# Conditioning products and token routing reordered in a hybrid trunk step on one Trainium2 core

### What does this kernel compute?

```python
mod = SiLU(cond) @ w_ada[l] + b_ada[l]    # shift1, scale1, gate1, shift2, scale2, gate2; 6 * 1024 wide
h   = x * (1 + scale1) + shift1           # cond = c_ctx for context tokens, c for latent tokens
u   = h @ w_in[l]
...
def _moe(h, router, w_gate, w_up, w_down):      # layer 1: 640 tokens, 8 experts, two for each token
    logits = (xt @ router).astype(jnp.float32)
    top_v, top_i = lax.top_k(logits, TOP_K)
    probs = jax.nn.softmax(top_v, axis=-1)
    combine = jnp.einsum('nk,nke->ne', probs, jax.nn.one_hot(top_i, N_EXPERTS, dtype=jnp.float32))
    for e in range(N_EXPERTS):
        out = out + combine[:, e:e + 1] * _swiglu(xt, w_gate[e], w_up[e], w_down[e])
```

### Which lines change?

At the start, the conditioning vectors are loaded first, on a queue ahead of the weight blocks, and are turned and passed through SiLU on their own; the parameter rows of layer 0 move to the queue of SyncE. The first two groups of four early conditioning blocks are multiplied before the tokens are transposed, the other two after. Two blocks share TensorE in two column groups, and one product turns four blocks back. In the routing the router becomes the weights, in four column groups of 32 columns, and the tokens move; five products add the groups and turn the logits back. The ranks come from six products in place of 20 (and two counting products move ahead of the logits). VectorE's steps that need no logits go ahead of them, steps that do not depend on each other no longer wait for each other, and the scatter is released when the row numbers are there. The first expert's fetch is waited for in two parts. The conditioning vectors leave the parameter rows.

The removed lines of the start stand in the listing above; for it only the new lines are shown here, and eight columns of indentation are left out.

```diff
       ("sc_conv_w", 3 * J), ("gdn_conv_w", 9 * J)]
-    rows_b = [("conv_w", CONV_K * J), ("c", KD), ("c_ctx", KD)]
...
 cond = sb("cond", [P, KD, CG])
-group_sum = sb("group_sum", [P, 2])
...
 w_narrow = sb("w_narrow", [P, KD, 2 * LR + 3 * H])
-router = sb("router", [P, KD, NE])
+router = sb("router", [P, KD, CG])
...
+class EarlyModulations:
+    def __init__(self):
+        self.base, count = parts["ada"]
         self.groups = count // PER
+        self.kept, self.turned, self.added = (sem(f"early_{n}") for n in ("kept", "turned", "added"))
     def products(self, pe, g):
         if g >= 2:
+            pe.wait_ge(self.kept.sem, self.kept.at(g - 1))
             pe.wait_ge(self.added.sem, self.added.at(g - 1))
+        for first in range(0, PER, 2):
+            for i in (first, first + 1):
+                block_landed(pe, self.base + g * PER + i)
             for k in range(KD):
+                for i in (first, first + 1):
+                    w = ring_view((self.base + g * PER + i) % RING, KD)
+                    ins = nc.tensor.matmul(bank(g % 2)[i * CG:(i + 1) * CG, 0:P], cond[:, k, :], w[:, k, :],
+                                           start=(k == 0), stop=(k == KD - 1), skip_group_check=True)
+                    if k == KD - 1:
+                        ins.then_inc(ring_used.sem, ring_used.up())
     def keep(self, act, g):
         act.wait_ge(ring_used.sem, ring_used.at(self.base + (g + 1) * PER))
         if g >= 2:
             act.wait_ge(self.turned.sem, self.turned.at(g - 1))
+        nc.scalar.activation(ada_rows[:, g % 2, :], bank(g % 2)[:, 0:P], ACT.Copy)\
+            .then_inc(self.kept.sem, self.kept.up())
     def turn(self, pe, g):
         pe.wait_ge(self.kept.sem, self.kept.at(g + 1))
+        nc.tensor.matmul(bank(g % 2)[:, 256:256 + 2 * PER], ada_rows[:, g % 2, :],
+                         ident[:].rearrange("p (i c) -> p i c", c=CG)[:, :, 0:2], start=True, stop=True)\
+            .then_inc(self.turned.sem, self.turned.up())
     def add(self, dve, g):
+        i, m = ada_blocks[g * PER]
         dve.wait_ge(self.turned.sem, self.turned.at(g + 1))
         nc.vector.scalar_tensor_tensor(
+            out=mods[i][:, m:m + PER, :],
+            in0=bank(g % 2)[:, 256:256 + 2 * PER].rearrange("p (m s) -> p m s", s=2),
             scalar=1.0 if m // KD in (1, 4) else 0.0,
             in1=pa[:, i, m:m + PER].unsqueeze(2).to_broadcast([P, PER, 2]), op0=ALU.add, op1=ALU.add)\
             .then_inc(self.added.sem, self.added.up())
...
+def start():
+    stage_in, stage_in_odd = sem("stage_loaded"), sem("stage_of_odd_layers_loaded")
+    c_in = sem("start_c_loaded")
+    ident_built, memsets = sem("start_ident_built"), sem("start_memsets")
+    c_turned, cond_built = sem("start_c_turned"), sem("start_cond_built")
+    turned, copied = sem("start_turned"), sem("start_copied")
+    x_turned, x_kept = sem("x_turned"), sem("x_kept")
+    stage = wide[:, :, 0:P]
+    early = EarlyModulations()
+    def parameter_rows(l):
+        for rows, at, half in ((rows_a, at_a, 0), (rows_b, at_b, 1)):
+            for n, count in rows:
+                w = a[n][l]
+                if len(w.shape) == 2:
+                    w = w.rearrange("a b -> (a b)")
+                src = w.rearrange("(k p) -> k p", p=P)
+                yield stage[at[n]:at[n] + count, 2 * l + half, :], src
     with nc.Block() as block:
         @block.sync
         def _(sp):
+            sp.dma_start(c_rows[0:KD, :], a["c_ctx"].rearrange("(k p) -> k p", p=P)).then_inc(c_in.sem, c_in.up(16))
+            sp.dma_start(c_rows[KD:2 * KD, :], a["c"].rearrange("b (k p) -> (b k) p", p=P))\
+                .then_inc(c_in.sem, c_in.up(16))
+            for n in range(2):
+                load_block(sp, n)
+            for l in range(0, DEPTH, 2):
+                for dst, src in parameter_rows(l):
+                    sp.dma_start(dst, src).then_inc(stage_in.sem, stage_in.up(16))
+            for n in range(2, 8):
+                load_block(sp, n)
+            sp.dma_start(x_rows[0], a["x_prompt"][0]).then_inc(x_in.sem, x_in.up(16))
+            sp.dma_start(h[:].rearrange("p k t -> p (k t)")[:, D:TT * D].rearrange("p (t f) -> p t f", f=D),
+                         a["x_sample"][0].rearrange("(t p) f -> p t f", p=P)).then_inc(x_in.sem, x_in.up(16))
+            load_ahead(sp, "ada", 2)
         @block.gpsimd
         def _(pool):
+            nc.gpsimd.memset(ident[:], 0.0).then_inc(ident_built.sem, ident_built.up())
+            pool.wait_ge(ident_built.sem, ident_built.n)
+            nc.gpsimd.affine_select(out=ident[:], in_=ident[:], compare_op=ALU.not_equal, fill=1.0,
+                                    base=0, pattern=[[-1, P]], channel_multiplier=1)\
+                .then_inc(ident_built.sem, ident_built.up())
+            nc.gpsimd.memset(cond[:], 0.0).then_inc(memsets.sem, memsets.up())
+            nc.gpsimd.memset(w_lr[:], 0.0).then_inc(memsets.sem, memsets.up())
+            nc.gpsimd.memset(router[:], 0.0)
+            nc.gpsimd.memset(eps_col[:, 0:1], EPS)
+            nc.gpsimd.memset(eps_col[:, 1:2], 1e-6)
+            for l in range(1, DEPTH, 2):
+                for dst, src in parameter_rows(l):
+                    pool.dma_start(dst, src).then_inc(stage_in_odd.sem, stage_in_odd.up(16))
+            pool.wait_ge(memsets.sem, memsets.n)
+            load_small(pool, 0)
         @block.tensor
         def _(pe):
+            pe.wait_ge(ident_built.sem, ident_built.at(2))
+            pe.wait_ge(c_in.sem, c_in.at(c_in.n))
+            nc.tensor.transpose(psum[:, 1, 512:512 + 2 * KD], c_rows[:], ident[0:2 * KD, 0:2 * KD])\
+                .then_inc(c_turned.sem, c_turned.up())
+            pe.wait_ge(cond_built.sem, cond_built.at(2))
+            early.products(pe, 0)
+            pe.wait_ge(stage_in.sem, stage_in.at(stage_in.n))
+            pe.wait_ge(stage_in_odd.sem, stage_in_odd.at(stage_in_odd.n))
+            for l in range(DEPTH):
+                nc.tensor.transpose(psum[:, 1, (2 * l) * P:(2 * l) * P + n_a], stage[0:n_a, 2 * l, :],
+                                    ident[0:n_a, 0:n_a])
+                nc.tensor.transpose(psum[:, 1, (2 * l + 1) * P:(2 * l + 1) * P + n_b],
+                                    stage[0:n_b, 2 * l + 1, :], ident[0:n_b, 0:n_b])\
+                    .then_inc(turned.sem, turned.up())
+            early.turn(pe, 0)
+            early.products(pe, 1)
+            early.turn(pe, 1)
+            pe.wait_ge(x_in.sem, x_in.at(x_in.n))
+            for t in range(TT):
+                if t >= 2:
+                    pe.wait_ge(x_kept.sem, x_kept.at(t - 1))
+                for k in range(KD):
+                    ins = nc.tensor.transpose(psum[:, 2 + t % 2, k * P:(k + 1) * P],
+                                              x_rows[t][:, k * P:(k + 1) * P], ident[:])
+                ins.then_inc(x_turned.sem, x_turned.up())
+            for g in range(2, early.groups):
                 early.products(pe, g)
+                if g >= 3:
                     early.turn(pe, g - 1)
+            early.turn(pe, early.groups - 1)
         @block.scalar
         def _(act):
+            act.wait_ge(c_turned.sem, c_turned.at(1))
+            act.wait_ge(memsets.sem, memsets.at(1))
+            for s in range(2):
+                nc.scalar.activation(cond[:, :, s], psum[:, 1, 512 + s * KD:512 + (s + 1) * KD], ACT.Silu)\
+                    .then_inc(cond_built.sem, cond_built.up())
             for g in range(early.groups):
                 early.keep(act, g)
+            act.wait_ge(early.added.sem, early.added.at(early.groups))
+            act.wait_ge(x_kept.sem, x_kept.at(TT))
             for k in range(1, KD, 2):
                 for s, (t0, t1) in enumerate(SEQS):
                     nc.scalar.activation(h[:, k, t0:t1], x[:, k, t0:t1], ACT.Identity,
+                                         scale=mods[0][:, KD + k, s:s + 1], bias=mods[0][:, k, s:s + 1])
+        @block.vector
+        def _(dve):
+            dve.wait_ge(turned.sem, turned.at(DEPTH))
+            for l in range(DEPTH):
+                nc.vector.tensor_copy(pa[:, l, 0:n_a], psum[:, 1, 2 * l * P:2 * l * P + n_a])\
+                    .then_inc(copied.sem, copied.up())
+                nc.vector.tensor_copy(pb[:, l, 0:n_b],
+                                      psum[:, 1, (2 * l + 1) * P:(2 * l + 1) * P + n_b])\
+                    .then_inc(copied.sem, copied.up())
+            dve.wait_ge(copied.sem, copied.n)
+            early.add(dve, 0)
+            early.add(dve, 1)
+            for t in range(TT):
+                dve.wait_ge(x_turned.sem, x_turned.at(t + 1))
+                nc.vector.tensor_copy(x[:, :, t * P:(t + 1) * P],
+                                      psum[:, 2 + t % 2, :].rearrange("p (k n) -> p k n", n=P))\
+                    .then_inc(x_kept.sem, x_kept.up())
+            for g in range(2, early.groups):
+                early.add(dve, g)
```

(155 more changed lines are left out.)

36 lines of the change are left out of this document (3 added, 33 removed).

### What does the profiler show before the change?

One profiled execution on the slowest core, in us unless ns is written; L12 is line 12 of the kernel. 1 busy time (PEld: TensorE's weight loads), 2 busy tenths in 40 slices (PEclk: granted clock), 3 DMA queues, 4 the chain that ended last, 5 costly groups with the idle time before them and its releaser, 6 DMA issues. The chain is left out here.

```text
span 2753.6 us, 48130 instructions
## 1 busy us (share of the span) xinstructions
PE 2427.2 (88%) x20558; PEld 1995.3 (72%) x20559; DVE 947.5 (34%) x1682; ACT 716.0 (26%) x1156; POOL 285.9 (10%) x454
## 2 busy tenths in 40 slices
PE   5999678978899999979996799875999999999992
PEld 4555468877799999945555688765987444999992
DVE  1634236653422222227423466432121000322125
ACT  1142242243321122131412422332121000322124
POOL 3300001211300000100000122012011000111102
PEclk8999889999999999989998999977999999999996
DMA  6122140022322223132122300313664222877763
GB/s 224 54 54 61 58 154 7 3 71 85 100 83 86 62 71 99 47 85 54 54 61 74 124 7 3 93 31 136 206 205 131 78 87 67 286 261 269 234 239 119
DMA packets 209654, 290.45 MB, mean 105 GB/s; under 512 B 22226, under 2 KB 159796, under 8 KB 209459
## 3 DMA queue, kind: packets, MB, share of 16 engines
q1 hardware_dynamic: 191344, 264.80, 30.1%
q0 software_dynamic: 15520, 22.11, 2.4%
q10 hardware_dynamic: 2595, 0.63, 0.1%
HBM read 289.56 MB, written 29.36 MB: 116 GB/s over the span
## 5 line engine op out<-in xcount | busy, mean ns | idle before, releaser
L2622 PE MATMUL psum<-h_after,ring 128*128 128x128 f32 (+3 forms) x2816 | 484.3, 336 | 11.6 <-ACT h_after L2689 5.9
L2622 PEld LDWEIGHTS psum<-h_after,ring 128*128 128x128 f32 x2816 | 398.4, 196 | 97.5 <-issue 96.4
L2638 PE MATMUL psum<-u_closing,ring 128*128 128x128 f32 (+3 forms) x1408 | 236.6, 330 | 0.0
L787 PE MATMUL psum<-h_after,ring 128*128 128x512 f32 (+1 forms) x832 | 227.9, 436 | 7.6 <-PEq L613 7.6
L787 PE MATMUL psum<-h_first,ring 128*128 128x512 f32 (+1 forms) x832 | 228.0, 436 | 5.0 <-PEq L613 5.0
L2638 PEld LDWEIGHTS psum<-u_closing,ring 128*128 128x128 f32 x1408 | 193.6, 191 | 42.1 <-issue 41.9
L2770 DVE TENSOR_TENSOR u_closing<-work_closing,psum 128x640 f32<-128x640 f32 x88 | 72.2, 821 | 407.9 <-PE psum L2622 405.1
L787 PEld LDWEIGHTS psum<-h_after,ring 128*128 128x128 f32 x832 | 126.7, 192 | 108.5 <-issue 108.0
L787 PEld LDWEIGHTS psum<-h_first,ring 128*128 128x128 f32 x832 | 126.7, 192 | 105.9 <-issue 105.5
L2008 PE MATMUL psum<-ffn_trunk_high,ffn_weights_high 128*128 128x320 f32 x704 | 162.1, 311 | 10.1 <-DVE ffn_trunk_low L2411 10.0
L2696 ACT ACTIVATE work_closing<-psum 128x640 f32<-128x640 f32 x88 | 61.9, 703 | 385.8 <-PE psum L2622 385.8
(11 more groups left out here) (569 smaller groups left out, 3643.6 us busy)
## 6 DMA issues: line engine op xcount, KB each, us to landing
ring<-in_w_ada_dram SPq DMA_DIRECT2D x96, 512.0 KB, 4.6
ring<-in_moe_w_gate_dram SPq DMA_DIRECT2D x88, 512.0 KB, 4.3
ring<-in_moe_w_up_dram SPq DMA_DIRECT2D x88, 512.0 KB, 4.3
ring<-in_moe_w_down_dram SPq DMA_DIRECT2D x64, 704.0 KB, 5.6
ring<-in_w_in_dram SPq DMA_DIRECT2D x52, 512.0 KB, 3.8
ring<-in_ffn_w_gate_dram SPq DMA_DIRECT2D x22, 512.0 KB, 3.8
ring<-in_ffn_w_up_dram SPq DMA_DIRECT2D x22, 512.0 KB, 3.7
ring<-in_ffn_w_down_dram SPq DMA_DIRECT2D x16, 704.0 KB, 4.4
```

Of the source, the lines that this page charges most:

```text
L787: ins = nc.tensor.matmul(psum[0:m, n % 4, c0:c1], w[:, k, :], h[:, k, c0:c1], start=(k == 0), stop=(k == KD - 1))
L2622: ins = nc.tensor.matmul(psum[:, i % 4, c0:c1], w[:, k, :], h[:, k, c0:c1], start=(k == 0), stop=(k == KD - 1))
L2638: ins = nc.tensor.matmul(psum[:, m % 4, c0:c1], w[:, k, :], hidden[k][:, c0:c1], start=(k == 0), stop=(k == FT - 1))
```

### How fast was the old version?

| what | value |
|---|---|
| median of three runs | 2754.04 us |
| profiled execution | 2755.35 us |
| its span | 2753.6 us |
| TensorE busy | 2427.2 us (88%) |
| VectorE busy | 947.5 us (34%) |
| ScalarE busy | 716.0 us (26%) |
| GpSimd busy | 285.9 us (10%) |
| mean granted TensorE clock | 0.941 |

### What was expected?

Chains of short steps bound start and routing, with DMA engines the start's limit at 328 GB/s. Savings of 8 + 16.5 + 3.9 = 28.4 us take 2754.04 to about 2726 us, between 2717 and 2736.

### Did it help?

Faster: a run takes 0.84% less time than it did.

| what | before | after |
|---|---|---|
| median | 2760.81 us (6 runs) | 2734.43 us (6 runs) |
| lowest and highest run | 2753.97 and 2765.94 us | 2729.14 and 2741.31 us |
| profiled execution | 2755.35 us | 2741.31 us |
| its span | 2753.6 us | 2739.6 us |
| TensorE busy | 2427.2 us | 2422.4 us |

The ratio is 0.9916 (95% interval 0.9897 to 0.9935): 0.84% faster, some 23 us. Both kernels spread by about 12 us from run to run, and the two profiled executions differ by 14.0 us only, as the one after is the slowest of its six. So the two traces are read stage by stage. The marks are the first product of the first projection, of the routing, of the first expert, and of the final part.

A forecast was written before the change was run, and what follows sets the result against it.

The forecast's parts named there:

- the second term: Routing, first product to scatter: scatter starts about 19.5 us in, against 36.2, saving 16.5 us.
- The start: Before the first projection: 11 MB streams almost without a stop, last block near 37 us, projection near 45.5, 8 us saved.
- such a cost: At the start: parameters issued ahead of the blocks cost what the fetch and the earlier release give.
- The logits: In the routing: router as weights, 4.4 us at half clock; logits stand 7.5 us after the start, 9.7 saved.
- the strongest argument against the change: Routing and start: wide logits stay 17 us plus 3 turning back, parameters delay start; 2755 us (within 0.5%: 0.06).
- From the logits to the scatter: In the routing: ranks follow the logits 5 us later; scatter starts only about 19.5 us into the routing.
- The named wait: In the routing: the exponential waits behind ScalarE's five copies, split by the ranks, and VectorE waits for it.
- The fetch: At the first expert: waiting for two fetches of 1.3 us each instead of five saves 3.9 us.

### Why was the prediction wrong at the start and right in the main in the routing?

**What the change did.** It made the kernel 0.84% faster (ratio 0.9916, interval 0.9897 to 0.9935), against a forecast of 1.0%: 2754.04 us down to 2726, by 8 us at the start, 16.5 from the routing's first product to the scatter of the token rows, and 3.9 at the first expert's fetch. In the traces these three gave 0.5, 19.1 and 1.9, 21.5 us in place of 28.4. That the sum is not further off is in part luck: the second term came out 2.6 us too small, which hides a third of the miss at the start. The forecast also counted from a median of three runs; 19 later runs of the kernel before have a median of 2761.01. The gain is the routing's: from its first product to the first expert 62.74 us became 41.75. With the new start alone the kernel took as long as before (ratio 0.9999, interval 0.9985 to 1.0012).

**The start: the step that failed.** The prediction let the DMA engines stream 11 MB "almost without a stop", with the last conditioning block landing near 37 us and the first projection starting near 45.5; the wait of that block for a free slot was not in it. The block landed at 43.5, and the projection started at 53.13 (53.65 before). The bandwidth was there: up to 412 GB/s in the stretches between 21 and 33 us. But the ring has six slots, and a slot comes free when TensorE has used its block. The tokens landed at 28.02, and their turning kept TensorE until 34.9; only then were blocks 8 and 9 used, and blocks 14 and 15 asked for. The DMA engines ran at 105 and 111 GB/s from 33 to 39 us. With only these two blocks loaded into a free buffer, right behind the tokens, the projection started at 47.74. So the wait for the slots cost 5.4 us of the 8 that were forecast. Some 1.7 us of that goes with the clock: TensorE stood still from 39.5 to 43.53 us, the granted clock was 0.51 from 42 to 45, and the last pair of blocks took 3.63 us where a pair at full clock took 1.94. The other 2.2 us (47.74 against 45.5) are a second thing that the forecast left out. With the free buffer all was loaded by about 36 us, near the forecast 37, but TensorE had the tokens to turn (from 28.24 to 36.0) and eight blocks still to multiply behind them (to 41.9). What held the tokens until 28 us was not tried. One candidate is in the trace of the changed kernel: 14 issues of parameter rows stand on the queue of SyncE between the second block and the third, from 2.51 to 7.09 us, and from 6 to 9 us the DMA engines moved 78 GB/s; the prediction had named such a cost, among its risks.

**The logits: right, to 0.1 us.** Forecast was that eight moves of the tokens past the router, four column groups side by side, take 4.4 us at half clock, and that the logits stand after 7.5 us, 9.7 earlier. They took 4.50 us at a granted clock of 0.50, and stood after 7.62, 9.63 earlier. (The products in four groups that the forecast scaled from, 48 of 128 columns in 2.83 us, give 2.36 us at full and 4.7 at half clock, not 2.2 and 4.4; the measured time lies between.) In the first projection 640 columns past 128 columns of weights take 1.10 us (229.5 us of TensorE for 208 such moves, at a granted clock of 0.99), which by estimate would be 17.7 us for eight at half clock; the four groups did overlap nearly fourfold. The Trainium skill, "TensorEngine Tiling (Array Packing)", Overview, gives a speedup of up to four times for a small dimension of at most 32, here the columns of weights; the trace agrees, with 3.9. So the strongest argument against the change, logits of 17 us again that neither overlap nor leave half clock, failed on the overlap; half clock they did not leave. The logits are the largest part: with the old logits put back alone, the routing took 54.77 us in place of 41.75, so they are worth 13.0 of the 21 us.

**From the logits to the scatter: right way, too small.** Forecast was 12 us from the logits to the scatter (19.5 into the routing), with ScalarE's exponential behind its five copies as the last wait. It took 9.49 (17.11 into the routing, 19.06 saved in place of 16.5). The named wait is in the trace: the ranks were done at 1867.4 us, the exponential came at 1870.12, and VectorE stood for 4.51 us until it was done. What was mis-sized is the work between. With the old logits put back alone this stretch took 11.70 us, close to the forecast; the new logits themselves shorten it by 2.2 us, as the ranks start 2.34 us after the logits' copy and not 4.64. Behind the new logits TensorE turns the tokens at a granted clock of 1.00, behind the old ones at 0.53, and one tile is turned before the logits stand. The forecast carried nothing for either.

**The fetch: right way, mis-sized.** Waiting for two fetches in place of five was to save 3.9 us, three issues of 1.3 us. It saved 1.94: 6.25 us from the first fetch to the first expert, against 8.19. With the new start alone, and the wait for all five, it was 8.94, so the saving varies by some 0.8 us. The prediction took it that a fetch lands equally long after its issue. With the change the second fetch, issued until 1893.74, let TensorE go on at 1897.62, 3.9 us later; before, the fifth had landed 1.9 us after its issue ended. The first expert uses two of the five blocks (16 turnings, eight for each), so the later fetches have few rows or none to bring. That this makes them land sooner is argued, not tried.

**The stretch between, where nothing changed.** In the profiled pair 12.74 us of the gain seem given back before the routing (1790.00 and 1802.74 us), and 5.18 us won among the experts. With the new start alone the first of these stretches took 1801.0 us, the experts 782.6 (783.55 with the change, 788.73 before), and the whole kernel no longer than before over ten runs; with the new routing alone the first stretch took 1797.5. So the one trace of before has a short first stretch and long experts, and neither difference is shown to be the change's. It is not quite excluded for the first: all four traces with the new start lie between 1800.7 and 1803.1 us, the two with the old one at 1790.0 and 1797.5, and the ten runs of the new start alone leave room for a loss of 3.3 us. The granted clock goes with the length: 0.95 and 0.94 in the two, and over 19 runs of the kernel before, the fastest had a mean clock of 0.941 (2751.54 us) and the slowest 0.931 (2772.5 us). The Trainium skill, "TensorE: Matmul & The Clock Gate", Part 1, says that the number of products at the lower clock, when a kernel starts, varies from run to run of one kernel. These runs agree in so far as their mean clock varies, from 0.931 to 0.941; at which products it fell was not followed.

What stays open: the new routing alone gave a ratio of 0.9941 (0.9916 to 0.9967), about 7 us less gain than the whole change. The intervals overlap, and no run here tells whether the new start and the new routing help each other.

### What carries over to other kernels?

Work that is moved ahead of a load buys little if the buffers of that load come free only behind other work (0.5 us here, of 8): for a ring, write down which product frees the slot of the last block, and what the engine does before it. Products of few columns can be turned round, so that the long operand moves and the narrow one sits in column groups; count the turning back into it (here 2.2 us, from the last wide product to VectorE's copy), and look at what the engine does behind them, which gained 2.2 us too. And where the runs of one kernel spread by 20 us, compare traces stage by stage, and test a part alone before a lengthening of unchanged code is laid to the change.

### What did the runs show of the hardware?

A wait of TensorE between two bursts cost twice here: after it had stood still for 4.03 us the last two conditioning blocks ran at half clock (granted clock 0.51 from 42 to 45 us; 3.63 us, where a pair at full clock took 1.94). The first two pairs, at 6.86 and 13.55 us, took 3.63 and 3.62 us as well, at a granted clock that the profile shows as 1.00; no run here explains that. In the routing the granted clock stayed at 0.50 through 17.21 us of 8-column products without a gap. With these products put back into the new routing, the first turnings of tokens behind them still ran at 0.53 (24 records in 5.07 us). The wide logits ran at 0.50 too, for 4.50 us, but behind them the clock was 1.00 from 1862 to 1870 us.
